# Hybrid layer with mixture of experts: preparation moved into the input projection, delta rule and attention joined in another order, output projection in split products

### What does this kernel compute?

```python
def reference(x, positions, ...):
    h = rms_norm(x, norm_mix_w)                      # 1024 tokens x 1024
    q_a, k_a, v_a, z_a, a_a, b_a, c_q, c_kv, k_r = split(h @ w_in)
    o_a = gated_deltanet(...)   # conv, silu, l2 norm, 4 heads of 128, chunks of 64, triangular solve
    o_b = mla(...)              # up projection, rotary, 8 heads, causal by chunks, softmax, rms norm
    x = x + concatenate([o_a, o_b], -1) @ w_out      # 1024 x 1024
    x = x + moe_ffn(rms_norm(x, norm_ffn_w))         # 32 experts, top 4 of them per token, d_ff 1024
    return rms_norm(x, norm_final_w)
```

### What does the change do?

- The small preparation of decay rates and rotary angles, which stood at the head of `mix`, is done in pieces between the heads of the input projection; the z stores go to another queue, and `mix` waits for them only where it reads z. The up-projection weights of attention are loaded from ScalarE's queue.
- In `mix` the up projection and the turning of queries and keys are two steps each, and the joined order has new positions. The first XT is made in two operations from a product prepared earlier, ahead of AT and QKT.
- In `route` the output projection has three split products in place of one full one; its weights and the mixed rows are split for that, and the order of steps changes.
- In the experts the order of the last two weight units and of the activation's remainder changes in narrow items. Some semaphores are joined.

```diff
+            prepared.load(sp)
...
-            sp.wait_ge(consts_in, 32)
+            for i in range(NT):
+                sp.wait_ge(z_ready, i + 1)
+                sp.dma_start(m.gdn_in[i * P:(i + 1) * P, 3 * GW:4 * GW], z_out[i]).then_inc(m.z_stored, 16)
+            sp.wait_ge(consts_in, 96)
...
-            def store_z(i):
-                pool.wait_ge(z_ready, i + 1)
-                pool.sem_inc(pool_turn, 1)
-                pool.dma_start(m.gdn_in[i * P:(i + 1) * P, 3 * GW:4 * GW], z_out[i]).then_inc(z_stored, 16)
...
             square_c(NT - 1)
+            exponents, sines = prepared.look_up(act)
             for c in range(HEADS):
+                if c == 4:
+                    exponents()
+                if c == 6:
+                    sines()
...
+                if 2 < c < 8:
+                    pieces[c - 3]()
                 convolve(c, 0)
...
-            pe.wait_ge(consts_in, 16)
+            pe.wait_ge(consts_in, 80)
...
+class Prepared:
+    def work_out(self, dve):
+        link = Chain(dve, self.chain).link
+        m, angle, turns, high, low, wrap = self.m, self.angle, self.turns, self.high, self.low, self.wrap
+        x, y, s, s2, p, eb = self.x, self.y, self.s, self.s2, self.p, self.eb
+        reduced = [(part, whole) for part in _parts_of_two_pi(5) for whole in (high, low)]
+
+        def reduce(some):
+            for part, whole in some:
+                link(dve.scalar_tensor_tensor(out=angle, in0=whole, scalar=-part, in1=angle, op0=ALU.mult, op1=ALU.add))
+
+        def rates():
+            dve.wait_ge(self.loaded, 80)
+            link(dve.tensor_tensor(x, m.ab[:, :, 0:GH], bc(self.dt_bias.unsqueeze(1), [P, NT, GH]), ALU.add))
...
+        def angles():
+            reduce(reduced)
+
+        def wrapped():
+            link(dve.tensor_scalar(m.cos[:], angle, float(np.pi / 2), None, ALU.add))
+            link(dve.tensor_scalar(wrap, m.cos[:], float(np.pi), -float(2 * np.pi), ALU.is_gt, ALU.mult))
+            link(dve.tensor_tensor(m.cos[:], m.cos[:], wrap, ALU.add))
+            link(dve.tensor_scalar(m.cos[:], m.cos[:], BELOW_PI, -BELOW_PI, ALU.min, ALU.max))
+            dve.tensor_scalar(m.sin[:], angle, BELOW_PI, -BELOW_PI, ALU.min, ALU.max).then_inc(self.asked, 1)
+            dve.wait_ge(self.looked_up, 3)
...
+        return rates, angles, wrapped, softplus, turned_keys
...
-_ATTEND = ["up", "turn", "score0"]
+_ATTEND = ["queries", "keys", "turn_queries", "turn_keys", "score0"]
...
-_AHEAD = [1, 2, 3, 5, 7, 9, 11, 12, 12, 13, 14, 15, 17, 17, 19, 20, 22, 24, 25, 29, 31, 31, 31]
+_AHEAD = [4, 6, 7, 7, 9, 10, 13, 16, 17, 20, 21, 22, 24, 26, 27, 28, 29, 31, 31, 32, 32, 33, 33]
...
-            for k in range(KQ):
-                sp.dma_start(w_uq[:, k, :], A["w_uq"][k * P:(k + 1) * P, :]).then_inc(weights_in, 16)
-            for k in range(KKV):
-                sp.dma_start(w_ukv[:, k, :], A["w_ukv"][k * P:(k + 1) * P, :]).then_inc(weights_in, 16)
...
+                    if n == 1:
+                        g_dve.wait(pe, "QKT", t)
...
+                if step == "keys":
...
-                if step == "turn":
+                if step == "turn_queries":
                     a_dve.wait(pe, "rope", t)
-                    a_act.wait(pe, "v1", t)
                     for b in range(2):
                         for c in range(4):
                             last = pe.transpose(pS4[b][0:QK, c, :], qh[:, 4 * b + c, :], ident)
                         a_pe.mark(last, f"qT{b}")
+                if step == "turn_keys":
+                    a_dve.wait(pe, "v0", t)
+                    a_act.wait(pe, "v1", t)
                     for b in range(2):
...
-                    g_act.wait(dve, "diff_exp", t)
-                    g_dve.mark(dve.tensor_tensor(decay[:], diff[:], over_heads(m.c("causal")), ALU.mult), "decay")
...
+                    g_act.wait(dve, "diff_exp", t)
+                    g_dve.mark(dve.tensor_tensor(decay[:], diff[:], over_heads(m.c("causal")), ALU.mult), "decay")
+
+
+                    g_dve.wait(dve, "decay", t)
+                    g_dve.mark(dve.tensor_tensor(X[:], decay[:], over_heads(m.c("level0")), ALU.mult), "decay0")
...
                 if step == "overlap":
                     g_pe.wait(dve, "AT", t)
+                    g_dve.wait(dve, "decay0", t)
+                    g_dve.mark(dve.tensor_tensor(first[:], gA[:], X[:], ALU.mult), "first")
+                    g_dve.wait(dve, "first", t)
+                    g_dve.mark(dve.tensor_tensor(XT[:], over_heads(ident), first[:], ALU.subtract), "XT")
                     g_dve.mark(dve.tensor_tensor(AT[:], gA[:], decay[:], ALU.mult), "AT")
                     g_pe.wait(dve, "QKT", t)
                     g_dve.mark(dve.tensor_tensor(QKT[:], gB[:], decay[:], ALU.mult), "QKT")
-                if step == "x0":
-                    g_dve.wait(dve, "AT", t)
-                    g_dve.mark(dve.tensor_tensor(first[:], AT[:], over_heads(m.c("level0")), ALU.mult), "first")
-                    g_dve.wait(dve, "first", t)
-                    g_dve.mark(dve.tensor_tensor(XT[:], over_heads(ident), first[:], ALU.subtract), "XT")
                 if step[0] == "z" and step[1:].isdigit():
                     n = int(step[1:])
...
-            look_up(act)
+            for k in range(KQ):
+                act.dma_start(w_uq[:, k, :], A["w_uq"][k * P:(k + 1) * P, :]).then_inc(weights_in, 16)
+            for k in range(KKV):
+                act.dma_start(w_ukv[:, k, :], A["w_ukv"][k * P:(k + 1) * P, :]).then_inc(weights_in, 16)
...
+                for q in range(4):
+                    if b:
+                        sp.wait_ge(w_split, q + 1)
+                    sp.dma_start(w_raw[q], A["w_out"].rearrange("(k p) f -> p k f", p=P)[:, 2 * q:2 * q + 2, 512 * b:512 * b + 512])\
+                        .then_inc(w_loaded[q], 16)
...
-            def out_products(u, b, tiles):
+            def out_products(u, b, tiles, parts=False):
+                cols = slice(512 * b, 512 * b + 512)
                 for k in tiles:
-                    done = pe.matmul(pOut[b][:], mixT[u][:, k, :], w_out[:, k, 512 * b:512 * b + 512],
-                                     start=k == 0, stop=k == KD - 1)
+                    if parts and k % 2 == 0:
+                        pe.wait_ge(w_split, k // 2 + 1)
+                    pe.matmul(pOut[b][:], mix_hi[u][:, k, :], w_hi[:, k, cols], start=k == 0, stop=False)
+                    pe.matmul(pOut[b][:], mix_hi[u][:, k, :], w_lo[:, k, cols], start=False, stop=False)
+                    done = pe.matmul(pOut[b][:], mix_lo[u][:, k, :], w_hi[:, k, cols], start=False, stop=k == KD - 1)
                 return done
 
...
                 x_dve.wait(pe, "x2", i, back=1)
-                pe.wait_ge(w_loaded[0], 16)
-                out_products(u, 0, range(KD))
+                out_products(u, 0, range(KD), parts=first)
+                if not last:
+                    turn_mixed(i + 1, 1 - u)
                 if first:
                     spread_ffn()
                     turn_bias(0)
                     turn_bias(1)
                 else:
                     turn_h2(i - 1, 1 - u)
-                pe.wait_ge(w_loaded[1], 16)
-                out_products(u, 1, range(KD // 2))
+                pe.wait_ge(w_split, 8)
+                out_products(u, 1, range(2))
                 if not first:
                     router(i - 1, 1 - u)
-                if not last:
-                    turn_mixed(i + 1, 1 - u)
-                out_pe.mark(out_products(u, 1, range(KD // 2, KD)), "out")
+                out_pe.mark(out_products(u, 1, range(2, KD)), "out")
                 if first:
                     turn_bias(2)
                     turn_bias(3)
                 else:
+                    count_earlier(i - 1, 1 - u)
                     turn_gates(i - 1, 1 - u)
-                    count_earlier(i - 1, 1 - u)
...
+            def split_weights(b):
+                for q in range(4):
+                    part = (slice(None), slice(2 * q, 2 * q + 2), slice(512 * b, 512 * b + 512))
+                    act.wait_ge(w_loaded[q], 16 * b + 16)
+                    act.copy(w_hi[part], w_raw[q]).then_inc(w_high, 1)
...
+            def take_mixed(i, u):
+                mix_act.wait(dve, "mix_hi", i)
+                dve.scalar_tensor_tensor(out=mix_lo[u][:, 0:4, :], in0=pT[0][:], scalar=gdn_w[:], in1=mix_hi[u][:, 0:4, :].bitcast(F32),
+                                         op0=ALU.mult, op1=ALU.subtract)
+                for k in range(4):
+                    done = dve.scalar_tensor_tensor(out=mix_lo[u][:, 4 + k, :], in0=pT[1][:, k, :], scalar=mla_w[:, k:k + 1],
+                                                    in1=mix_hi[u][:, 4 + k, :].bitcast(F32), op0=ALU.mult, op1=ALU.subtract)
+                mix_dve.mark(done, "mix_lo")
+
+            def split_weights(b):
+                for q in range(4):
```

(154 more changed lines are left out.)

121 lines of the change are left out of this document (58 added, 63 removed).

### What does the profiler show before the change?

One profiled execution on the slowest core, in us unless ns is written; L12 is line 12 of the kernel. 1 busy time (PEld: TensorE's weight loads), 2 busy tenths in 40 slices (PEclk: granted clock), 3 DMA queues, 4 the chain that ended last, 5 costly groups with the idle time before them and its releaser, 6 DMA issues. The chain is left out here.

```text
span 2826.2 us, 40018 instructions
## 1 busy us (share of the span) xinstructions
PE 2550.1 (90%) x12894; PEld 2055.5 (73%) x12894; DVE 1865.9 (66%) x2356; ACT 1347.0 (48%) x1709; POOL 353.2 (12%) x290
## 2 busy tenths in 40 slices
PE   7999688888887985999999999999999999999992
PEld 7887577777774544787787787777778778778772
DVE  4662455555553447868777777777776877877884
ACT  4442233323323213655656655655665665565563
POOL 1121111111111121110110110110110111011010
PEclk9999899999998997999999999999999999999996
DMA  3232100000002226778868877877877876876886
GB/s 123 68 90 74 61 15 15 15 15 15 15 4 98 82 75 250 263 238 299 275 212 305 267 239 280 280 246 269 290 258 259 289 259 226 295 269 216 292 262 249
DMA packets 232586, 519.31 MB, mean 184 GB/s; under 512 B 29808, under 2 KB 32112, under 8 KB 232544
## 3 DMA queue, kind: packets, MB, share of 16 engines
q1 hardware_dynamic: 215712, 475.18, 47.6%
q0 software_dynamic: 15680, 42.00, 6.3%
q10 hardware_dynamic: 1152, 1.61, 0.2%
HBM read 485.62 MB, written 43.32 MB: 187 GB/s over the span
## 5 line engine op out<-in xcount | busy, mean ns | idle before, releaser
L2378 DVE TENSOR_TENSOR w_lo<-raw,w_hi 128x2048 fp32r<-128x2048 f32 x400 | 904.3, 2288 | 231.8 <-ACT w_hi L2254 231.7
L2254 ACT CAST w_hi<-raw 128x2048 fp32r<-128x2048 f32 x400 | 747.8, 1905 | 41.0 <-DMA raw<-in_w 33.0
L2093 PE MATMUL eH<-w_hi,x_hi 128*128 128x512 f32 x1056 | 420.5, 398 | 0.0
L2094 PE MATMUL eH<-w_lo,x_hi 128*128 128x512 f32 x1056 | 420.2, 398 | 0.0
L2095 PE MATMUL eH<-w_hi,x_lo 128*128 128x512 f32 x1056 | 415.5, 393 | 0.0
L2093 PEld LDWEIGHTS eH<-w_hi,x_hi 128*128 128x128 f32 x1056 | 198.9, 188 | 47.9
L2095 PEld LDWEIGHTS eH<-w_hi,x_lo 128*128 128x128 f32 x1056 | 198.6, 188 | 47.9
L2094 PEld LDWEIGHTS eH<-w_lo,x_hi 128*128 128x128 f32 x1056 | 199.0, 188 | 45.1
L2057 POOL DMA_INDIRECT y<-act_y,main_places x33 | 52.6, 1595 | 1428.3 <-ACT act_y L2336 824.6
L2093 PE MATMUL eY<-w_hi,act_hi 128*128 128x512 f32 x528 | 221.7, 420 | 4.3 <-DVE act_lo L2439 3.9
L2095 PE MATMUL eY<-w_hi,act_lo 128*128 128x512 f32 x528 | 211.7, 401 | 0.0
(11 more groups left out here) (418 smaller groups left out, 4474.6 us busy)
## 6 DMA issues: line engine op xcount, KB each, us to landing
raw<-in_w SPq DMA_DIRECT2D x402, 1024.0 KB, 6.6
const_sb<-in_w_in SPq DMA_DIRECT2D x32, 256.0 KB, 2.7
gdn_in<-gdn_o POOLq DMA_DIRECT2D x12, 512.0 KB, 3.8
gdn_o<-in_x SPq DMA_DIRECT2D x8, 512.0 KB, 3.8
w_out_sb<-in_w_out SPq DMA_DIRECT2D x2, 2048.0 KB, 11.7
x<-in_x SPq DMA_DIRECT2D x8, 512.0 KB, 4.0
h_rows<-h SPq DMA_DIRECT2D x8, 512.0 KB, 2.7
y<-x SPq DMA_DIRECT2D x8, 512.0 KB, 3.6
```

The lines of the kernel that those rows point to most:

```text
L2093: pe.matmul(out, hi, w_hi[s][:, at:at + 512], start=start, stop=False)
L2094: pe.matmul(out, hi, w_lo[s][:, at:at + 512], start=False, stop=False)
L2254: hi_act.mark(act.copy(w_hi[u % SPLIT][:], raw[u % RAW][:]), f"u{u}")
L2378: lo_dve.mark(dve.tensor_tensor(w_lo[u % SPLIT][:], raw[u % RAW][:], w_hi[u % SPLIT][:].bitcast(F32), ALU.subtract), f"u{u}")
```

### What were the times without the change?

| | |
|---|---|
| measured time, median of 3 | 2824.96 us (2823.64 to 2826.19) |
| profiled execution, its own time | 2828.08 us |
| its span in the trace | 2826.2 us |
| TensorE busy | 2550.1 us (90%) |
| VectorE busy | 1865.9 us (66%) |
| ScalarE busy | 1347.0 us (48%) |
| GpSimd busy | 353.2 us (12%) |
| mean granted TensorE clock | 0.965 |

### What did the forecast say?

The prediction took TensorE to bound nearly every stage, so its waiting time counts. Experts, delta rule with attention, stage change and output projection gave 2825 - 34 - 26 - 8 - 8 = 2749 us, range 2718 to 2785.

### Faster or slower?

Faster: a run takes 3.4% less time than it did.

The changed kernel takes 2729.6 us (median of 4 runs, 2728.66 to 2730.44) against 2825.38 us for the one before, measured beside it. The ratio is 0.9662, with a 95% interval from 0.9645 to 0.9678: 95.8 us less.

The account below looks back on a forecast made before the run.

Parts of the forecast that it names:

- Experts, 34 us forecast: Experts, items without an overflow: act_lo made ahead of a 2.28 us weight remainder ends most of 41.8 us waiting; 34 us gained.
- a little comes back: Experts: some of the removed wait returns as TensorE waits for remainders now made later; included in the 34 us.
- Delta rule with attention, 26 us forecast: Stage `mix`: shorter waits for the first XT (18.3 us) and later ones (11.4 us), some merely moving; 26 us gained.
- about 1.3 us less per turn: Delta rule: two operations instead of four stand before the first XT, saving about 1.3 us in each turn.
- attention steps filling the chain's gaps: Stage `mix`: more attention steps fill the gaps of the delta rule's chain; part of the 26 us.
- some waits to move: Stage `mix`: some of TensorE's waits merely move instead of going; allowed for in the 26 us.
- Output projection, 8 us forecast: Output projection: split products save 25 us over 8 tiles, less VectorE's added operations and splitting the matrix; about 8 us left.
- priced at 0.89 us: Output projection: a full-precision product takes 0.89 us, three split ones 0.70; sixteen per tile save 3.1 us.
- VectorE's five new operations: Output projection: five more operations per tile inside the routing chain, about 2 us, and TensorE waits for that chain.
- Stage change, 8 us forecast: Before the up projection: TensorE's 19.0 us idle for weights shrinks through fewer transfers ahead, ScalarE's queue, earlier preparation; 8 us gained.

### Why was the prediction right, and where its terms were off?

The forecast was 2749 us, 76 us less, with a range of 2718 to 2785 us; the measured time is 2729.6 us, 95.8 us less. Direction and range held. The main cause of the gain is that TensorE, which bounds the stage `mix` (delta rule with attention) and the experts, waits much less there: its waits fell from 71.6 to 30.3 us in `mix` and from 57.1 to 36.4 us in the experts. `mix` became 45.4 us shorter and the experts 30.0 us, of the 98.1 us between the traces' landmarks. Two things in `mix` carry this, a new order of the joined steps and a first XT that is not made beside GpSimd's products; in the experts it is the order of the activation's remainder and the weight remainders alone. The two in `mix`, set back together, return 34.7 of the 45.4 us; the rest went with the granted clock.

- **Experts, 34 us forecast, 30.0 us measured.** The step was that in narrow items the activation's remainder goes ahead of a weight remainder of 2.28 us, which ends a wait of 41.8 us, and that a little comes back. Setting only this order back gave 29.4 us back (2759.01 us). The composition was different from the forecast: the wait of 41.8 us for the activation's remainder (`act_lo`) fell by 32.5 us, the waits for the remainder of x and for `act_lo` ahead of the products rose by 13.4 us, all waits together fell by 20.7 us, and about 11 us came from the granted clock, which the forecast left out (length times (1 - granted clock) is 15.6 us before and 4.6 us after). Behind eight of the 16 waits of 2.6 us the clock had dropped (0.83 and 0.74 in the two stretches of 4 us around one); now only one wait is that long, 3.0 us in the last item.
- **Delta rule with attention, 26 us forecast, 45.4 us measured: the term that was mis-sized most.** The failed step is "about 1.3 us less per turn" for the first XT, which counted two saved operations of 0.69 us. The way from AT in PSUM to XT shrank by 3.0 us a turn, from 4.43 to 1.42 us, and TensorE's wait for it fell from 18.3 to 3.4 us over the 8 turns. The other half of it is that the two remaining operations were 1.26 and 1.63 us long while GpSimd's level products ran beside them and 0.69 us each without. With four operations again, but GpSimd's products held back until XT is made, the kernel took 2729.67 us, no more than the changed one; with four operations and GpSimd beside them it took 2754.75 us. So the overlap with GpSimd is what made the first XT dear: without it, four operations cost the kernel no more than two, and turns at full clock take 64.5 us either way. (The two need a product made ahead, of 1.41 us, that the four do without.) The Trainium skill, page "SBUF — State Buffer", section "Who interferes with whom", says that a VectorE instruction with two SBUF inputs contends with a GpSimd instruction that reads SBUF. The trace agrees: both operations have two SBUF inputs and fell from 1.26 and 1.63 to 0.68 and 0.69 us when only GpSimd's start was moved; the operation that makes QKT reads one input from PSUM, ran beside GpSimd's first level product for 0.64 us, and still took 0.69 us. VectorE is not always the one that is held up: another of its operations with two SBUF inputs took 0.68 us beside GpSimd, whose own product was the long one (1.84 us, the next one 1.03 us).
- **The new joined order** is worth 24.0 us with the new XT in place: with the order of before alone the kernel took 2752.22 us, and the waits for the level steps (11.4 and 9.7 us) and for attention's copies (11.1 and 11.0 us) were back. The forecast put part of its 26 us on attention steps filling the chain's gaps and expected some waits to move; these mostly went, and one moved, the wait for attention's `probs` (8.5 us before, 14.9 us now).
- **Granted clock in `mix`: missing from the sum.** Length times (1 - granted clock) is 27.2 us before and 20.0 us after. Waits (-41.3 us) and clock (-7.2 us) together are 48.5 us, close to the 45.4 us measured. With both parts of `mix` set back, the order and the four operations, the waits were those of before within about 1 us, yet the stage was 10.7 us shorter than before and the clock lost 16.8 us instead of 27.2 us. Why the clock dropped less often there stays open: the earlier preparation, the other queues and the split steps were still in, and none of them was set back alone.
- **Output projection, 8 us forecast, 17.9 us measured** (20.9 us over the tiles, less 3.0 us ahead of the first). Two steps were off in opposite directions. A full-precision product was priced at 0.89 us from a row's duration, which contains the tail of the last product; by starts it is 0.87 us, and the split ones take 0.71 us for three, so a tile saves 2.5 us and not 3.1 us. And VectorE's five new operations, put at 2 us on the routing chain, take 1.78 us but fit into time in which VectorE waited for the router's products. With one full-precision product of the high parts in place of three (the low parts are still made and not used), a tile took 19.6 us instead of 17.3 us and the kernel 2744.83 us: TensorE sets the pace of a tile. The splitting of the weights shows in the first tile, where TensorE waits 8.5 us for their low part.
- **Stage change, 8 us forecast, 4.8 us measured.** The forecast took a little too much off the idle time before the up projection: it fell by 5.9 us, from 19.0 to 13.1 us, and the weights' transfer still ends it. Besides, the input projection ends 1.1 us later (281.0 instead of 279.9 us), although TensorE is busy 70.0 of 70 us in both stretches from 140 to 280 us. Which part of the change shortened the idle time was not tried; no run set the queue or the preparation back.

### What carries over to other kernels?

When an elementwise operation on the critical chain is longer than its twins of the same shape, look at what GpSimd does beside it before counting operations: starting GpSimd a little later can give the same gain as a rewrite. When waits of 2 to 3 us on TensorE are removed, read the granted clock of the stretches behind them too, since in the experts it was about a third of the gain. And price a product by the distance of starts, not by the duration of a merged row.

### What did the runs show of the hardware that I had not expected?

- Two of VectorE's 128x512 operations on two SBUF operands, which started while a 128x512 product of GpSimd was running, took 1.26 and 1.63 us; moving only GpSimd's start took both back to 0.68 and 0.69 us.
- The hold-up goes the other way too. Beside operations of VectorE that follow one another closely, the first of them begun before GpSimd's product, VectorE kept its 0.68 us and GpSimd's product was long. Of GpSimd's two products of k_in and k_rate in a turn, the first takes 1.84 us in the kernel before and 2.44 us in the changed one, where one more such operation of VectorE (decay, 0.68 us) runs beside it. The operation after that, decay times the level mask, takes 1.41 us, and GpSimd's second product 1.48 us instead of 1.03 us.
- A pause of 2.6 us on TensorE can be followed by a stretch at a lower granted clock (0.74 over 4 us) although the engine was busy without a gap before it; of the 16 such waits in the experts before, eight were followed by one.
